# A streaming encoder on 8 cores: another order of work and of PSUM banks in differential attention

### What is the reference?

```python
def diff_attn_core(q, k, v, bias, mask, lam):       # 8 heads, two softmax maps each, dk 64, dv 128
    s = jnp.einsum('bqhmd,bkhmd->bhmqk', q, k, preferred_element_type=jnp.float32) * (A_DK ** -0.5)
    s = s + jnp.transpose(bias, (2, 3, 0, 1))[None]
    if mask is not None:
        s = jnp.where(mask, s, NEG)
    p = jax.nn.softmax(s, axis=-1)
    a = p[:, :, 0] - lam * p[:, :, 1]  # (B,H,Q,K)
    return jnp.einsum('bhqk,bkhe->bqhe', a.astype(v.dtype), v)

def diff_out(o, subln_g, w_o, lam_init):
    B, S = o.shape[:2]
    o = rms_norm(o, subln_g) * (1.0 - lam_init)
    return o.reshape(B, S, A_V) @ w_o

def run_trunk(...):
    for i in range(DEPTH):
        h = rms_norm(x, norm_mix_g[i])
        # i even: diff_prompt / diff_sample (mixer A), i odd: swa_prompt / swa_sample (mixer B)
        x = x + o
        x = x + sq_relu_mlp(rms_norm(x, norm_mlp_g[i]), mlp_w_up[i], mlp_w_down[i])
    return rms_norm(x, final_norm_g), ...
```

### What was edited?

1. In a turn the order was scores, half the filling work, `pv` of the turn before, bias, the rest of the filling work. It becomes scores, `pv` of the turn before, then the filling work in one stretch, with the bias multiplication in VectorE's order at half of it.
2. `var`, `F3` and `F4` come two turns after the group's last values and `T` three, where it was one and two.
3. The transposes of a pair of key tiles (`KT`) come one pair later, between the two halves of a pair, and output tiles no longer come between the halves.
4. Banks of the filling work are chosen by which was left longest ago, where they alternated by count; ahead of a mixer's first scores all 8 banks are used. Mixer B's `KC` comes at unit 18.

```diff
     for pr in range(9):
         if pr < 8:
             yield ("KV", h, pr, 0), 8 * mm_ns(256)
+        if pr > 1:
+            yield ("KT", h, pr - 2), 2 * mm_ns(128)
         yield ("KV", h, pr, 1), 8 * mm_ns(256)
-        if pr > 0:
-            yield ("KT", h, pr - 1), 2 * mm_ns(128)
+    yield ("KT", h, 7), 2 * mm_ns(128)
     yield ("KT", h, 8), mm_ns(128)
...
-        whole = len(it) < 4 or it[3] == 1
+        if len(it) == 4:
+            whole = it[3] == 1
         while whole and len(outs) > len(tiles) * (1 - ns / total):
             items.append(outs.pop(0))
...
-        fill_until(share / 2)
         pos = mlp_norm.pos
...
             put(("pv", m))
             if lastg:
                 put(("F2", fin, h, gi))
-                for d, kind in ((1, "var"), (1, "F3"), (1, "F4"), (2, "T")):
+                for d, kind in ((2, "var"), (2, "F3"), (2, "F4"), (3, "T")):
                     late.append((ti + d, (kind, fin, h, gi)))
                 fin += 1
+        fill_until(share / 2)
         for n in steps:
             put(("mul", n))
         fill_until(0)
...
-    out, n = {}, 0
-    for it in order:
-        key = it
+    out, left = {}, {}
+    start = order.index(("qk", 0))
+    last = {}
+    for i, it in enumerate(order):
         if it[0] in ("Q", "KV") and len(it) == 4:
-            key = it[0:3]
-        elif it[0] == "O" and it[1:] != () and len(it) == 3 and order[0][0] != "K":
-            for dh in range(2):
-                out[it + (dh,)] = 6 + n % 2
-                n += 1
+            last[it[0:3]] = i
+    for i, it in enumerate(order):
+        if it[0] in ("Q", "KV") and len(it) == 4:
+            keys = [it[0:3]]
+        elif it[0] == "O" and order[0][0] != "K":
+            keys = [it + (dh,) for dh in range(2)]
+        elif it[0] in ("K", "V", "Q", "QS", "KC", "KN", "KT", "T", "O", "nt", "flip"):
+            keys = [it]
+        else:
             continue
-        elif it[0] not in ("K", "V", "Q", "QS", "KC", "KN", "KT", "T", "O", "nt", "flip"):
-            continue
-        if key not in out:
-            out[key] = 6 + n % 2
-            n += 1
+        for key in keys:
+            if key in out:
+                continue
+            banks = [b for b in (range(8) if i < start else (6, 7))]
+            out[key] = min(banks, key=lambda b: left.get(b, b - 8))
+            left[out[key]] = last.get(key, i)
     return out
...
-    early = [("V", 1), ("KC",), ("K", 2), ("V", 2), ...]
-    late = {20: [("QS",)]}
+    early = [("V", 1), ("K", 2), ("V", 2), ...]
+    late = {18: [("KC",)], 20: [("QS",)]}
```

More of the change, by code:

```diff
@@ L310, in order_of_B @@
     mlp_norm = NormStream(("M", li, 0), list(range(8)))
-    early = [("V", 1), ("KC",), ("K", 2), ("V", 2), ("K", 3), ("V", 3), ("K", 4), ("V", 4), ("KN", 15), ("KN", 16)]
-    late = {20: [("QS",)]}
+    early = [("V", 1), ("K", 2), ("V", 2), ("K", 3), ("V", 3), ("K", 4), ("V", 4), ("KN", 15), ("KN", 16)]
+    late = {18: [("KC",)], 20: [("QS",)]}
     outs = []
```

### What does the profiler show before the change?

One profiled execution on the slowest core, in us unless ns is written; L12 is line 12 of the kernel. 1 busy time (PEld: TensorE's weight loads), 2 busy tenths in 40 slices (PEclk: granted clock), 3 DMA queues, 4 the chain that ended last, 5 costly groups with the idle time before them and its releaser, 6 DMA issues.

```text
span 3771.6 us, 74381 instructions; the slowest of 8 cores (3748.2 to 3771.6 us)
## 1 busy us (share of the span) xinstructions
PE 3427.6 (91%) x25252; PEld 1824.0 (48%) x25252; DVE 1933.9 (51%) x3835; ACT 1398.0 (37%) x2527; POOL 582.8 (15%) x909
## 2 busy tenths in 40 slices
PE   5888888799999899999978888878999999999999
PEld 3555554344444454444446555544444445444444
DVE  4555556553445565444444555665435356653444
ACT  3555544522222562131225555444212136522222
POOL 1232322001111000011122222210110120001010
PEclk8999999899999999999999999989999999999999
DMA  9332332046464313563643232312546460246463
GB/s 162 51 55 42 56 55 46 12 62 84 56 86 52 43 24 41 77 85 51 87 59 58 49 51 44 58 30 29 77 63 85 54 76 9 40 62 86 83 93 89
DMA packets 380661, 228.47 MB, mean 61 GB/s; under 512 B 136960, under 2 KB 338608, under 8 KB 380304
## 3 DMA queue, kind: packets, MB, share of 16 engines
q0 software_dynamic: 291888, 170.22, 36.8%
q1 hardware_dynamic: 88416, 53.48, 5.1%
HBM read 348.88 MB, written 43.92 MB: 104 GB/s over the span
## 4 chain that ended last, share of the span: by engine, by line
PE 77%; DVE 8%; issue 5%; DMA 4%; POOL 2%; ACT 2%; SPq 1%; DVEq 0%; ACTq 0%; POOLq 0%
PE ps L1085 25%; PE ps L1063 23%; PE ps L871 6%; PE ps L816 5%; PE ps L1041 3%; PE ps L974 3%; PE ps L786 3%; PE ps L911 2%; DVE X L1280 2%; PE ps L959 2%; PE ps L834 2%; DMA RING<-mlp_w_down 2%; POOL FA L1633 1%; DVE FA L1368 1%; PE ps L739 1%
## 5 line engine op out<-in xcount | busy, mean ns | idle before, releaser
L1085 PE MATMUL ps<-RING,ARENA 128*128 128x512 bf16 (+1 forms) x4352 | 952.8, 380 | 12.6 <-DMA RING<-mlp_w_down 7.0
L1063 PE MATMUL ps<-ARENA,RING 128*128 128x512 bf16 (+1 forms) x5120 | 929.5, 342 | 1.0 <-ACT FA L1230 1.0
L1280 DVE TENSOR_TENSOR X<-ps,X 128x512 f32<-128x512 f32 (+1 forms) x884 | 597.8, 689 | 624.1 <-PE ps L1085 527.5
L1230 ACT ACTIVATE FA<-ps 128x512 f32<-128x512 f32 (+1 forms) x640 | 320.6, 521 | 1398.5 <-PE ps L1063 1381.8
L1149 ACT ACTIVATE ARENA<-ps 128x768 bf16<-128x768 f32 (+2 forms) x688 | 561.6, 865 | 496.5 <-PE ps L786 495.3
L1085 PEld LDWEIGHTS ps<-RING,ARENA 128*128 128x128 bf16 (+1 forms) x4352 | 425.7, 99 | 520.2 <-issue 24.9
L1063 PEld LDWEIGHTS ps<-ARENA,RING 128*128 128x128 bf16 x5120 | 433.2, 98 | 481.6 <-issue 4.2
L1480 DVE TENSOR_TENSOR ARENA<-FA 128x512 bf16<-128x512 f32 (+1 forms) x640 | 371.1, 597 | 487.4 <-ACT FA L1230 487.4
L816 PE MATMUL ps<-ARENA 128*128 128x129 bf16 x4640 | 344.0, 224 | 45.5 <-DVE ARENA L1318 27.3
L1535 POOL DMA_DIRECT2D RING<-mlp_w_up x128 | 112.7, 882 | 1500.6 <-PE ps L1085 808.6
L816 PEld LDWEIGHTS ps<-ARENA 128*128 128x128 bf16 x4640 | 289.6, 100 | 96.5 <-issue 79.7
(11 more groups left out here) (109 smaller groups left out, 2568.8 us busy)
## 6 DMA issues: line engine op xcount, KB each, us to landing
RING<-mlp_w_up POOLq DMA_DIRECT2D x128, 512.0 KB, 10.2
RING<-mlp_w_down POOLq DMA_DIRECT2D x128, 512.0 KB, 17.3
a_k_prompt<-FA SPq DMA_DIRECT2D x128, 128.0 KB, 2.0
a_v_prompt<-FA SPq DMA_DIRECT2D x128, 128.0 KB, 2.2
RING<-a_w_qkv POOLq DMA_DIRECT2D x48, 256.0 KB, 7.7
X<-x_prompt SPq DMA_DIRECT2D x16, 512.0 KB, 15.9
y_prompt<-ARENA SPq DMA_DIRECT2D x16, 512.0 KB, 3.0
ARENA<-cache_a_k POOLq DMA_DIRECT2D x16, 256.0 KB, 8.5
```

The lines of the kernel that those rows point to most:

```text
L1063: m = pe.matmul(PS[bank][:, 0:m1 - m0], ring_w(rid, 256)[:, c, (fcc % 2) * 128:(fcc % 2) * 128 + 128], hT_ap(c, tg * 1024 + m0, tg * 1024 ...
L1085: m = pe.matmul(PS[banks[dh]][0:R, :], AT_ap(fcc, lc, lc + R), ring_o(rids[fcc // 2], fcc % 2, dh), start=(fcc == 0), stop=(fcc == 7))
L1230: act.activation(out=FA[:, nu % 2 * 512:nu % 2 * 512 + m1 - m0], in_=PS[nu % 4][:, 0:m1 - m0], func=AF.Relu).then_inc(a_relu.sem, a_relu.u ...
L1280: return dve.tensor_tensor(X[0:R, t, dh * 512:dh * 512 + 512], PS[bank][0:R, :], X[0:R, t, dh * 512:dh * 512 + 512], ALU.add)
```

### How fast was the old version?

| | |
|---|---|
| time, median | 3772.48 us |
| profiled execution, its own time | 3772.62 us |
| its span (core 7) | 3771.6 us |
| spans of the 8 cores | 3748.2 to 3771.6 us |
| TensorE busy | 3427.6 us, 91% |
| VectorE busy | 1933.9 us, 51% |
| ScalarE busy | 1398.0 us, 37% |
| GpSimd busy | 582.8 us, 15% |
| chain that ended last | PE 77%, DVE 8%, issue 5%, DMA 4%, POOL 2%, ACT 2% |

### What was expected?

TensorE was taken to bound the kernel, kept waiting by short waits in mixer A. Some 30 us saved less 8 added, net about 22 per mixer A, plus 4 in the prefixes: 48 us, so 3724 us (3665 to 3785, eight in ten).

### Did it help?

Run time stayed within half a per cent, up by 0.41%.

The changed kernel takes 1.0041 times the time of the kernel before, 95% interval 1.0024 to 1.0059: about 15 us slower, by 3772 us. The profiled execution took 3788.11 us, its span 3787.1 us; the median of all its runs is 3795.07 us, and of the kernel before beside them 3796.11 us.

The account below looks back on a forecast made before the run.

Parts of the forecast that it names:

- Bank waits: In mixer A, output and KV projections' waits for a bank just left: 36.7 us halved to about 18.
- The late bias and output tiles back to back: In each mixer A, values waiting for the bias and output tiles for their banks: about 8 us more.
- The transposes of finished heads: In mixer A, their 14.9 us of waits, 8.5 for GpSimd's scaled tile, fall to 3 with the sub-norm chain later.
- The eight banks ahead of the mixers: In the prefixes ahead of the mixers, using eight banks saves 4 us in all.
- mixer B: The prediction said that this mixer changes hardly; it gave no size.
- The strongest way to the other side: Most mixer A turns with near tiles wait some 0.4 us for bias: 83 lost, 60 gained, 3795 us; no separate chance.

### Why was the prediction wrong?

The prediction was 48 us faster, 3724 us, with 3665 to 3785 us as its range. The kernel got about 15 us slower, ratio 1.0041 (1.0024 to 1.0059).

**The main cause** is that the filling work of a turn (projections and output tiles, which share two PSUM banks) became one stretch behind the values. With half of it back ahead of the values (the split fill), and with it the bias multiplication directly behind them, the kernel took 0.9823 of the time of before (0.9778 to 0.9867), median 3700.78 us, and each mixer A 611 us instead of 657. So this part costs 1.0041 - 0.9823 = 2.2% of the time, about 82 us by 3772 (93 us by the two mixers A of core 5), and hides a gain of 1.8% that the other parts bring. About three quarters of it are the one stretch itself: with the bias early and all filling still in one stretch, the kernel took 0.9981. In this order the parts add up so, each by the ratio of a run in which it was the only difference to the one before it:

| | ratio to before | step, us by 3772 |
|---|---|---|
| banks by longest ago, mixer B's cached keys later | 0.9952 | -18 |
| and the order of key transposes and output tiles | 0.9937 | -6 (intervals overlap) |
| and the sub-norm chain a turn later | 0.9823 | -43 |
| and the filling in one stretch, bias still early | 0.9981 | +60 |
| and the bias at half of the filling (all of the change) | 1.0041 | +23 |

**Why one stretch costs so much.** VectorE has one order of work for everything: the copies of KV, the additions of output tiles to the residual, the bias, a head's finishing. An output tile takes TensorE 1.0 us, and VectorE 1.28 us to add; until then both banks of the filling work are held. Before, scores or values, which need other banks, came directly behind an output tile in 43 of 67 cases and gave VectorE that time, and a Q or KV projection piece in none. In one stretch scores or values came in 31 cases and a projection piece in 19. Where the tile came directly behind a group's last values, VectorE did 2.1 us of finishing first, and TensorE waited 2.67 us in one such case. In the first mixer A the waits for these additions rose from 23.0 to 55.0 us at nearly the same number, 48 and 52, and with half of the filling ahead of the values they were 35.8 us. With the whole change, but the additions cut to half their columns, they were 36.3 us and the kernel took 0.9916 of the time of before.

Against the kernel with half of the filling ahead of the values, the whole change made the first mixer A 46 us longer: 32 us of idle time and 14 us of slower matmuls. In the idle time the waits for additions grew by 19 us, for the bias by 10 and for GpSimd's scaled tile by 8, while those for ScalarE shrank by 7. So the additions are the largest single part of the loss, not all of it.

Point by point:

- *Bank waits should halve, by 18 us in each mixer A.* The prediction counted all waits of the output and KV projections and meant them as waits for copies. The copies' part did fall in the first mixer A, the waits for VectorE's KV copy from 15.7 to 4.9 us and for ScalarE's copies of Q from 12.6 to 2.5 us. But the waits of the two projections together went from 41.1 to 46.5 us: what they no longer waited for the copies they waited for the output additions. As a saving of time the term didn't come; with half of the filling ahead of the values the two waited 31.9 us.
- *The late bias and output tiles back to back should cost 8 us more in each mixer A.* This is the step that failed. It was measured at 32 us more for the output additions and 9 us more for the bias, in the first mixer A. The prediction said itself that VectorE empties such a bank no faster than TensorE fills it, and then put hardly any time on it: it never counted how often a filling piece would come right behind an output tile, nor that VectorE's finishing would stand ahead of the addition. It even counted the filling behind the values among the savings.
- *The transposes of finished heads should wait 12 us less for GpSimd's scaled tile, with the sub-norm chain (squares, their sum, root, scaling, transpose) a turn later.* With the whole change the wait went from 18.5 to 20.4 us. But the chain's move alone did nearly what was forecast, 22.9 to 12.1 us with the split fill and 29.8 to 20.4 us with one stretch; the one stretch took it back, 12.1 to 21.1 us with the bias early. The move is worth 22 to 24 us in each mixer A with the split fill, and 7 to 13 us with one stretch, so more than the prediction had for it. Scaling and transpose stay one turn apart; the extra turn lies between the squares and their sum. VectorE's waits for the squares went from 38.0 to 2.3 us in the first mixer A with the split fill. That its evictions come earlier for it, and that this is how TensorE gains, is argued from the order and not shown apart.
- *The eight banks ahead of the mixers should give 4 us, and mixer B hardly anything.* Ahead of the two mixers A it was 8 to 23 us together, by core, and mixer B became 8.4 and 6.9 us shorter. There TensorE had waited 7.1 us once for the cached keys of mixer B, whose transpose came too early; the trace of before had that line, and the prediction didn't look at mixer B.
- *The clock.* The prediction had no term for it, and between before and after it is small: TensorE was busy 524.1 and 525.7 us with the same matmuls of the first mixer A, at mean granted clocks of 0.96 and 0.94. But with half of the filling ahead of the values it was busy 512.0 us at 0.98; these are the 14 us of slower matmuls above. The granted clock of a stretch is here a mean between the two levels, 1.2 and 2.4 GHz. With the whole change it fell to the lower one eleven times in the first mixer A and stood there some 72 us in all; with the split fill it fell five times, for some 30 us. The first six of the eleven falls each came in a wait of 1.9 to 2.7 us for an output addition or within 2 us behind one; four more such waits, up to 600 us of the span, had no fall beside them. The Trainium skill, "TensorE: Matmul & The Clock Gate", Part 1, says that the clock is gated down when the engine hasn't been busy and is released by activity; this trace agrees in direction, with 0.94 at 131 us idle and 0.98 at 99 us idle. It isn't in step in every variant: with the new choice of banks alone it was 0.95 at 117 us idle, and with the bias early 0.96 at 125.

The strongest way to the other side that the prediction gave, a late bias that costs 83 us and a time of 3795 us, had the sign right and the cause wrong: with the bias put ahead of all the filling only 23 us came back. That its time lies near the measured one is luck.

What stays open: how the 60 us of the one stretch with an early bias divide between the additions' length and VectorE's place in its order, and by which waits of TensorE the chain's move pays. No run kept the one stretch and moved only the output tiles to its end, ahead of the scores, which would test the explanation directly.

### What carries over to other kernels?

Before gathering filling work into one stretch, count for each piece what comes next in TensorE's order and how long the engine that empties its bank needs for everything ahead of it in its own order; with two banks, a piece that is emptied slower than it is filled needs other work behind it. A change made of several parts should be timed by parts: here three that gained 1.8% were hidden behind one that cost 2.2%. A chain that crosses engines can gain from a turn between its first two steps, though its last step and the consumer keep their distance: look whether an engine that works in order stands still for the first result.

### What did the hardware show that was not expected?

- Idle time in many short waits cost more than itself: 32 us less idle time in a mixer A went with 14 us less busy time for the same matmuls, at a granted clock of 0.98 instead of 0.94.
- The granted clock fell to 1.2 GHz beside waits of 1.9 to 2.7 us: once at 236.6 us of the span, behind a wait of 2.54 us, and again at 349.2 us, behind the one of 2.67 us; from 350 to 352 us it was 0.50, and the KV piece there took 1.37 us where others took 1.03. No longer wait was near any of the first six falls in that mixer, and not every wait of that length had one beside it.
